# Whole weight tiles only between the projections of the other half, and the wait for the bias tables moved behind the keys' eviction

**Profiler page.** How to read it: one execution, slowest core, us unless ns; L and a number is a source line. 1 busy time by engine, 2 the same in 40 slices (tenths; PEclk the granted TensorE clock), 3 DMA queues, 4 the chain that set the end, 5 groups by cost and what they waited for, 6 DMA issues and landing times.

```text
span 2484.8 us, 32195 instructions
## 1 busy us (share of the span) xinstructions
PE 2362.2 (95%) x11352; PEld 1963.0 (79%) x11352; DVE 1409.2 (57%) x2947; ACT 809.0 (33%) x1705; POOL 1749.3 (70%) x2884
## 2 busy tenths in 40 slices
PE   8888899999999998999999998999999999999997
PEld 6767677888888886778888787778888877888885
DVE  4247546656565496236666288246666647645346
ACT  1025314555452121125553032034555412222221
POOL 6652377566666898766667789776556669989884
PEclk8988999999999999999999999999999999999998
DMA  5634233433323232343332233343333233333332
GB/s 180 206 98 128 95 102 97 123 102 98 85 77 97 91 111 82 122 119 96 102 100 87 92 110 94 119 119 102 94 89 94 68 94 94 112 109 119 100 95 76
DMA packets 325582, 259.61 MB, mean 104 GB/s; under 512 B 37611, under 2 KB 274479, under 8 KB 325423
## 3 DMA queue, kind: packets, MB, share of 16 engines
q1 hardware_dynamic: 318528, 251.39, 34.0%
q10 hardware_dynamic: 6895, 6.17, 0.8%
HBM read 236.81 MB, written 20.71 MB: 104 GB/s over the span
## 4 chain that ended last, share of the span: by engine, by line
PE 72%; DVE 11%; POOL 9%; DMA 3%; ACT 2%; issue 2%; SPq 0%; DVEq 0%; ACTq 0%
PE psum L888 37%; PE psum L1126 14%; POOL w_lo L867 6%; PE psum L914 6%; PE psum L1011 5%; PE psum L944 4%; POOL w_hi L865 3%; PE psum L967 3%; PE psum L998 3%; DVE room L1371 1%; DMA w_raw<-in_w_o 1%; DVE x_res L1704 1%; DMA w_raw<-in_w_up 1%; DMA w_raw<-in_w_in 1%; DVE conv L1480 1%
## 5 line engine op out<-in xcount | busy, mean ns | idle before, releaser
L867 POOL TENSOR_TENSOR w_lo<-w_raw,w_hi 128x256 fp32r<-128x256 f32 x1440 | 1143.9, 794 | 115.1
L865 POOL CAST w_hi<-w_raw 128x256 fp32r<-128x256 f32 x1440 | 675.2, 469 | 592.5 <-DMA w_raw<-in_w_up 300.6
L888 PE MATMUL psum<-x_hi,w_hi 128*128 128x512 f32 x1792 | 725.2, 405 | 27.8 <-POOL w_lo L867 18.1
L888 PE MATMUL psum<-x_hi,w_lo 128*128 128x512 f32 x1792 | 706.2, 394 | 0.0
L888 PE MATMUL psum<-x_lo,w_hi 128*128 128x512 f32 x1792 | 706.2, 394 | 0.0
L1126 PE MATMUL psum<-w_hi,hid 128*128 128x512 f32 x1408 | 443.9, 396 | 8.4 <-DVE x_res L1704 4.6
L888 PEld LDWEIGHTS psum<-x_hi,w_hi 128*128 128x128 f32 x1792 | 341.5, 191 | 107.7 <-POOL w_lo L867 26.0
L888 PEld LDWEIGHTS psum<-x_hi,w_lo 128*128 128x128 f32 x1792 | 341.1, 190 | 74.7
L888 PEld LDWEIGHTS psum<-x_lo,w_hi 128*128 128x128 f32 x1792 | 342.1, 191 | 67.2 <-issue 1.2
L1480 DVE SCALAR_TENSOR_TENSOR conv<-psum,prm_all,conv 128x511 f32<-128x511 f32 x176 | 131.6, 748 | 403.3 <-ACT conv L1288 403.2
L1126 PEld LDWEIGHTS psum<-w_hi,hid 128*128 128x128 f32 x1408 | 261.0, 189 | 63.3 <-DVE hid L1507 7.2
(11 more groups left out here) (135 smaller groups left out, 2547.9 us busy)
## 6 DMA issues: line engine op xcount, KB each, us to landing
w_raw<-in_w_up SPq DMA_DIRECT2D x176, 512.0 KB, 3.7
w_raw<-in_w_down SPq DMA_DIRECT2D x88, 512.0 KB, 3.6
w_raw<-in_w_in SPq DMA_DIRECT2D x36, 512.0 KB, 3.9
w_raw<-in_w_o SPq DMA_DIRECT2D x32, 512.0 KB, 3.6
qk_scratch<-stage_qk SPq DMA_DIRECT2D x48, 256.0 KB, 3.2
q_stack<-qk_scratch SPq DMA_DIRECT2D x72, 128.0 KB, 2.8
k_stack<-qk_scratch SPq DMA_DIRECT2D x36, 256.0 KB, 4.9
w_raw<-in_w_in SPq DMA_DIRECT2D x16, 384.0 KB, 3.5
```

Source lines behind the costliest of these rows:

```text
L865: nc.gpsimd.tensor_copy(w_hi[:, slot, cut], w_raw[:, slot, cut]).then_inc(s["w_high"], 1)
L867: i = nc.gpsimd.tensor_tensor(w_lo[:, slot, cut], w_raw[:, slot, cut], w_hi[:, slot, cut].bitcast(F32), ALU.subtract)
L888: mm = nc.tensor.matmul(o, w, v[:, k, :], start=(k == 0 and w is wh and v is x_hi[h]), stop=(k == KT - 1 and w is wl))
```

**Old kernel.**

| | us |
|---|---|
| median of 3 runs (lowest, highest) | 2489.14 (2485.75, 2492.73) |
| the profiled execution: its time, its span | 2487.38, 2484.8 |
| TensorE busy / GpSimd busy / VectorE busy | 2362.2 (95%) / 1749.3 (70%) / 1409.2 (57%) |
| TensorE's wait before the first `V` tile, for the keys' eviction | 7.6, once |
| weight loads of TensorE waiting for `w_lo`, in 780 to 860, 930 to 1100, 1330 to 1430, 1470 to 1660 and 1990 to 2070 us | 3.6 + 15.0 + 5.0 + 10.6 + 5.3 = 39.5 |

**Reference program.**

```python
for l in range(DEPTH):                                  # DEPTH = 2
    h = x @ w_in[l]                                     # 1024 -> 2048
    aq, ak, av, bq, bk, bv, cx = jnp.split(h, IN_OFFSETS, axis=-1)
    oa = swa_sink_attention(...aq, ak, av..., a_sink[l], bias_a)   # window of 128 keys, 6 heads
    ob = diff_attention(...bq, bk, bv..., lam, lam_init, b_subln_g[l], bias_table_b)   # causal by chunks, 6 heads
    oc = multiscale_pool(cx, c_pool_w[l], c_scale[l])
    mixed = jnp.concatenate([oa, ob, oc], axis=-1) @ w_o[l]
    x = layer_norm(ALPHA * x + mixed, ln1_g[l], ln1_b[l])
    x = layer_norm(ALPHA * x + conv_gated_mlp(x, w_up[l], conv_w[l], conv_b[l], w_down[l]), ln2_g[l], ln2_b[l])
```

**Patch.** In `merge`, a `P`, `V` or `O` event that is due is held back, with all that follows it in its list, while the next event of the feed-forward is one that splits a tile: a `U` with `part` above 0 or a `D` with `d % 4` above 0. The account of what is due runs on, so that at the next place that is allowed all that has come due stands in a row. In `stages`, `N 2` comes behind the keys' projection `ak` (`first[15]`), and `N 3` behind the first `V` event (`first[16]`).

```diff
+def splits_tile(e):
+
+    return (e[0] == "U" and e[5] > 0) or (e[0] == "D" and e[4] % 4 > 0)
+
+
 def merge(main, other, until=1.0):
...
     for e in main:
         while n < len(other) and due + share(other[n]) * each <= had + 1e-9:
+            if other[n][0] in ("P", "V", "O") and splits_tile(e):
+                break
             due += share(other[n]) * each
             out.append(other[n])
             n += 1
...
-    out += [("N", 0)] + first[9:11] + [("N", 1)] + first[11:15] + [("N", 2)] + first[15:16] + [("N", 3)]
+    out += [("N", 0)] + first[9:11] + [("N", 1)] + first[11:16] + [("N", 2)]
     for n, e in enumerate(first[16:]):
         out.append(e)
+        if n == 0:
+            out.append(("N", 3))
         if n >= 4:
             out.append(("X", 1, n - 4))
```

**Forecast.** The prediction took TensorE to bound the kernel and summed 5.9 us (earlier values), 24 us (weight waits) and 4 us (clock) to 34 us, so 2455 us, range 2436 to 2477 us.

**Effect.** Faster: a run takes 1.0% less time than it did.

The changed kernel takes 2463.89 us (2460.45 to 2464.10) against 2488.46 us (2485.75 to 2492.73) on the same chip: a ratio of 0.9895, 95% interval 0.9880 to 0.9911, so 24.6 us or 1.05% faster. The profiled execution has a span of 2458.7 us against 2484.8 us.

The account below looks back on a forecast made before the run.

Parts of the forecast that it names:

- The bias tables: At 80 us three bias-table operations delay the keys' eviction; moved behind it, TensorE should start the values 5.9 us earlier.
- Held slots: Where projections stand inside the other half's tiles, a split U and often a half-used D tile hold two of four slots.
- 24 of the 39.5 us go: Weight-load waits where projections stand inside the other half's tiles: 24 of 39.5 us go, though some eviction waits will show.
- 4 for the clock: Granted clock of 0.96 in the stretch with projections against 1.00 where feed-forward runs alone: some 4 us more given back.
- It isn't GpSimd's rate: Split-weight waits aren't from GpSimd's rate: busy 131 of 170 us with projections, 162 of 190 us in feed-forward alone.
- The strongest way to the other side: Rows of tiles drain slots faster than loads refill them; stalls grow 26 us against 5.9 gained: 2509 us; slower 0.05.

**Why the prediction was right, and which term was mis-sized.**

**The outcome and its cause.** The change makes the kernel 24.6 us faster (ratio 0.9895, interval 0.9880 to 0.9911). Most of that comes from the rule of whole tiles: alone it gives 18.9 us (0.9924, 0.9902 to 0.9947). Its cause is that tiles of the other half no longer pass through the four weight slots while an up-projection tile holds one of them half used. Of the 56 such tiles 33 stood inside an up-projection tile before and none after, and TensorE's loads waited 44.7 us for split weights before and 22.1 us after. With tiles held back inside up-projection tiles only, the time was 2459.6 us and the waits 16.8 us, the same gain; held back inside down-projection tiles only, it was 2477.2 us and 40.1 us. Nor is it a luckier clock: at one mean granted clock, 0.982, and in one series of runs, the kernel with tiles held back inside up-projection tiles only has spans of 2457.1 and 2458.5 us, the kernel before 2479.7 to 2483.7 us.

**The bias tables: 5.9 us forecast, 5.8 us measured.** The prediction said that three operations of 1.75, 1.95 and 2.16 us ahead of the keys' eviction keep TensorE from the values, and that what they feed is read late. Moved alone, they gave 5.8 us (0.9976, 0.9963 to 0.9988), an interval of 3 to 9 us, so that the two numbers agree to a tenth is luck; the wait for the keys fell from 7.6 to 2.1 us. What the prediction did not see is that the operations also wait for a load, which kept the first of them until 82.0, 83.7 and 83.7 us in three traces: with the tables still ahead of the keys the wait reached 11.3 us in one execution, so the move also takes out a wait whose length varies.

**Held slots: right as a mechanism.** The prediction said that a split up-projection tile, and often a half-used down-projection tile, hold slots while the projections pass through the others. The first is what counts; a tile that stands inside a half-used down-projection tile alone cost nothing visible (32 of 56 did so in the run at 2459.6 us, 11 in the changed kernel). One trace shows the holding itself: in the kernel before, with VectorE's scaling of the residual cut to 8 columns, SyncE's issue of a load waited 7.8 us for matmuls, GpSimd stood idle 3.64 us for that load, and TensorE then waited 4.23 us for a projection's weights. In that trace an up-projection tile alone is enough: 10.4 us of the waits stand at tiles inside one alone, 16.6 us at tiles inside both, 3.8 us at tiles inside a down-projection tile alone. Why a half-used down-projection tile, which holds a slot as well, costs so little is not shown.

**The mis-sized term: "24 of the 39.5 us go".** In the merged stretches the loads' waits fell from 39.5 to 16.9 us, by 22.6, close to the forecast. But a microsecond of a load's wait was priced as one of the kernel's time. The load runs ahead of its matmul, and while it waits, the matmul before it is still running: the matmuls' own waits for the same weights were 29.5 us before and 13.4 us after, 16.1 us less. Half of this was taken back by other waits of TensorE, among them new ones for evictions (2.9 us of an output projection's second half behind its first, 2.1 us of the norm's transposes): its idle time in the merged stretches fell by only 7.8 us, from 46.1 to 38.3. The prediction expected such waits, but too few of them.

That loads run ahead of matmuls is also in the Trainium skill, on its page "TensorE: Matmul & The Clock Gate" (section "Architectural detail: the array is 16× 32×32, not 1× 128×128"): TensorE's queue, it says, can pull weight loads ahead of matmuls in flight. The changed kernel's trace agrees: the load at 961.85 us waited 4.51 us, its matmul 4.09 us.

The merged stretches together became 16.1 us shorter in the traces, where the prediction had 24 and 4 for the clock, 28 in all. That this is again 16.1 is a coincidence: beside the 7.8 us of idle time, TensorE was busy 8.4 us less on the same matmuls. The granted clock rose (0.98 to 0.99 over 331 us, 0.97 to 0.98 over 185 us), which an estimate puts at some 5 us (0.01 x 331 + 0.01 x 185); the other 3 us are not explained. By this estimate the clock gave about the 4 us forecast, and the term of 24 came out at 7.8.

**"It isn't GpSimd's rate": half wrong.** The prediction judged by GpSimd's busy share over 170 us (131 us). Within it are stretches where it hardly had a pause (31.8 us busy of 35 from the 949th us); in the changed kernel it was busy 69 of the 73 us before the longest wait, its two operations at 1027 and 730 ns instead of 760 and 436, slowed for the most part beside VectorE's scaling of the residual. With that scaling cut to 8 columns, in one execution each, the changed kernel's weight waits behind the 160th us fell from 18.4 to 2.6 us; with the same cut in the kernel before, those in the merged stretches were still 33.3 us of 39.5. So held slots made most of the waits before, and GpSimd's rate made nearly all that are left after. In one execution of each the change gave 30.8 us with the cut (2461.3 to 2430.5), against 24.6 without it.

The Trainium skill's page "SBUF — State Buffer" (section "Who interferes with whom") states that a VectorE instruction with two inputs in SBUF contends with a GpSimd instruction that reads SBUF. The traces agree: cuts of 0.74 and 0.40 us became 1.66 and 1.39 us beside such operations.

**The strongest way to the other side did not come.** The prediction's way to end slower was rows of tiles that drain the slots faster than loads refill them, with 26 us more of stalls. It was not seen: the chain of waits now has rows of 96 to 120 matmuls, four or five tiles, without a break (21.76 us for 96 at 785.71 us), and the waits that remain went away when VectorE's scaling was cut.

**Open.** The changed kernel was 10.3 us ahead at its 753rd us, in one pair of traces, and the tables' move explains 5.8. In the attention between, TensorE was busy 3.8 us less on the same matmuls (566.4 to 562.6 us), which no run tells from the spread between executions.

**What to carry to other kernels.**

Where a ring of buffers is shared by two interleaved streams of work, put an item of one stream only where the other has no item half used: an item that is used in parts holds its buffer for as long as everything that is put between its parts. Try the kinds of item apart: here only one of two cost time. Price a wait by the engine that ends the work, here the matmuls' own idle time, and not by the waits of a stage that runs ahead of it; and expect other waits, which it had covered, to take part of the gain (here half). And judge whether a producer's rate is the limit in the stretch that ends at the wait, not by its share over a longer one.

**What the runs showed of the hardware.**

GpSimd's subtraction of 128 x 256 took 0.74 us by itself and 1.66 us beside VectorE's operations of 128 x 1024 on SBUF alone, its cast 0.40 and 1.39 us. Over the kernel this is small (mean 793 against 777 ns for the subtraction with those operations cut), but it comes bunched, and there it sets the pace (1027 ns on average over 73 us). The load of the bias tables let the three operations start at 80.1 us without a wait in the trace of the kernel before, and kept them until 82.0, 83.7 and 83.7 us in three others.
